# Layer 1's modulation summed on VectorE in the dense stage, its last batch combined between the projections

**Profiler page.** How to read it: one execution, slowest core, us unless ns; L and a number is a source line. 1 busy time by engine, 2 the same in 40 slices (tenths; PEclk the granted TensorE clock), 3 DMA queues, 4 the chain that set the end, 5 groups by cost and what they waited for, 6 DMA issues and landing times.

```text
span 1384.6 us, 19502 instructions
## 1 busy us (share of the span) xinstructions
PE 1300.9 (94%) x6279; PEld 1030.6 (74%) x6279; DVE 1033.3 (75%) x1434; ACT 875.6 (63%) x1347; POOL 33.5 (2%) x53
## 2 busy tenths in 40 slices
PE   4999889999989998869999999999999999999996
PEld 1886667777768866648878788788788788887884
DVE  5745664444355446679999899899999998998997
ACT  2645543343335465357877877777878778778784
POOL 0000000000000000000000000000000000000000
PEclk9999989999999996869999999999999999999998
DMA  9967835877643570349999999999999999999990
GB/s 366 382 260 278 302 135 181 312 263 271 241 166 140 197 304 1 129 167 370 372 381 369 375 377 365 365 389 376 372 370 374 376 371 375 371 361 362 384 390 31
DMA packets 66291, 414.32 MB, mean 299 GB/s; under 512 B 6976, under 2 KB 13376, under 8 KB 19264
## 3 DMA queue, kind: packets, MB, share of 16 engines
q1 hardware_dynamic: 63664, 404.22, 76.5%
q0 software_dynamic: 2304, 8.39, 1.6%
q10 hardware_dynamic: 272, 1.05, 0.2%
HBM read 404.46 MB, written 9.18 MB: 299 GB/s over the span
## 4 chain that ended last, share of the span: by engine, by line
PE 79%; issue 10%; DVE 5%; ACT 2%; DMA 2%; SPq 1%; DVEq 0%; ACTq 0%; POOL 0%; POOLq 0%
PE bank L1455 23%; PE bank L1457 23%; PE bank L1456 23%; PE bank L1473 2%; DMA raw<-in_w_static 2%; PE bank L1507 2%; DVE w_lo L478 2%; PE bank L1569 2%; PE bank L1703 1%; PE bank L1598 1%; ACT w_hi L472 1%; PE bank L1582 1%; PE bank L1797 1%; PE bank L1499 0%; DVE tmp L1251 0%
## 5 line engine op out<-in xcount | busy, mean ns | idle before, releaser
L478 DVE TENSOR_TENSOR w_lo<-raw,w_hi 128x1024 fp32r<-128x1024 f32 (+2 forms) x662 | 764.1, 1207 | 126.4 <-ACT w_hi L472 117.6
L472 ACT ACTIVATE w_hi<-raw 128x1024 fp32r<-128x1024 f32 (+2 forms) x662 | 648.9, 1042 | 56.4 <-PE bank L1457 55.5
L1455 PE MATMUL bank<-w_hi,xg_hi 128*128 128x512 f32 x704 | 285.3, 405 | 4.3 <-DVE xg_lo L1365 4.3
L1457 PE MATMUL bank<-w_hi,xg_lo 128*128 128x512 f32 x704 | 277.3, 394 | 0.0
L1456 PE MATMUL bank<-w_lo,xg_hi 128*128 128x512 f32 x704 | 276.0, 392 | 0.0
L1455 PE MATMUL bank<-w_hi,TH 128*128 128x512 f32 (+2 forms) x400 | 156.8, 392 | 3.7 <-ACT TH L682 2.2
L1455 PEld LDWEIGHTS bank<-w_hi,xg_hi 128*128 128x128 f32 x704 | 132.9, 189 | 29.4 <-issue 4.7
L1457 PEld LDWEIGHTS bank<-w_hi,xg_lo 128*128 128x128 f32 x704 | 132.6, 188 | 29.1
L1457 PE MATMUL bank<-w_hi,TL 128*128 128x512 f32 (+2 forms) x400 | 153.6, 384 | 0.0
L1456 PE MATMUL bank<-w_lo,TH 128*128 128x512 f32 (+2 forms) x400 | 153.6, 384 | 0.0
L1456 PEld LDWEIGHTS bank<-w_lo,xg_hi 128*128 128x128 f32 x704 | 133.1, 189 | 25.4
(11 more groups left out here) (287 smaller groups left out, 1175.4 us busy)
## 6 DMA issues: line engine op xcount, KB each, us to landing
raw<-in_w_moe SPq DMA_DIRECT2D x264, 1024.0 KB, 5.1
raw<-in_w_static SPq DMA_DIRECT2D x103, 1024.0 KB, 6.6
raw<-in_w_static SPq DMA_DIRECT2D x8, 576.0 KB, 6.5
raw<-in_w_static SPq DMA_DIRECT2D x4, 768.0 KB, 15.7
y_scr<-consts SPq DMA_DIRECT2D x4, 512.0 KB, 9.0
results<-y_scr SPq DMA_DIRECT2D x4, 512.0 KB, 7.3
x<-in_x SPq DMA_DIRECT2D x1, 1024.0 KB, 7.8
gate_a<-in_b_ada SPq DMA_DIRECT2D x2, 512.0 KB, 8.9
```

Of the source, the lines that this page charges most:

```text
L472: nc.scalar.activation(w_hi[:, u.hi_slot, hs], raw[:, u.slot, cs], ACT.Copy).then_inc(hi_ready, 1)
L478: nc.vector.tensor_tensor(w_lo[:, u.slot, cs], raw[:, u.slot, cs], w_hi[:, u.hi_slot, hs].bitcast(F32), ALU.subtract).then_inc(lo_ready, 1)
L1455: nc.tensor.matmul(dst, hi, wh, start=first, stop=False)
L1457: return nc.tensor.matmul(dst, lo, wh, start=False, stop=last)
```

**Starting point.**

| | before |
|---|---|
| time, median of 3 | 1386.49 us |
| the profiled execution: time / span | 1386.45 / 1384.6 us |
| mean granted TensorE clock | 0.965 |
| busy, share of the span | PE 94%, DVE 75%, ACT 63%, POOL 2% |
| DMA, mean over the span | 299 GB/s |
| in the dense stage, 240 to 300 us | PE 60.00 of 60 us, DVE 26.07, ACT 21.97, clock 1.00, 304 GB/s |
| 300 to 350 us | PE 50.00 of 50 us, DVE 23.89, ACT 19.01, clock 1.00, 249 GB/s |
| layer 1's projections, 430 to 440 us | PE 10.00 of 10 us, DVE 4.88, clock 1.00 |
| a unit's first two products of 512 columns in the chain of waits at 321 us | 0.23 us each |
| the groups of a modulation unit's matmuls | 384 passes in all, eight a unit, 593 ns median each, overlapping |

**Computes.**

```python
def reference(...):
    cond = silu(c)                                  # (1, 1024)
    for l in range(2):
        mod = cond @ w_ada[l] + b_ada[l]            # 1024 -> 6 * 1024
        sh_a, sc_a, gt_a, sh_f, sc_f, gt_f = split(mod)
        h = rms_norm(x, g_attn[l]) * (1 + sc_a) + sh_a
        x = x + (1 + gt_a) * token_mixer(h, ...)    # projections, two attentions, output projection
        h = rms_norm(x, g_ffn[l]) * (1 + sc_f) + sh_f
        y = swiglu(h, ...) if l == 0 else moe_ffn(h, ...)   # dense, then top 2 of 8 experts
        x = x + (1 + gt_f) * y
    return rms_norm(x, g_final)
```

**Modification.** All 24 units of layer 1 are now summed by VectorE in the dense stage: the first pass of a batch multiplies the unit by the condition's column, the next seven multiply and add to an accumulator of 128x2048 f32 in SBUF. The accumulators overlay buffers that are unused there; batches 0 and 1 share one. A point is half a block, and `ADA_DENSE` gives the units at each. The order of the batches is 0, 2, 1. `ada_combine` contracts the accumulator over the partitions: 16 matmuls of one column for the columns, one 128x128 by 512 for half a gate. Batch 2 is combined behind the projection groups 1, 2 and 3 of layer 1, and the second attention has no units, combines or takes. SyncE releases a buffer of such a unit by VectorE's count.

```diff
@@ -72,8 +72,10 @@
 
 
 ADA_UNITS = 8
-ADA_ATTENTION = {0: (2, 2, 1, 1, 1, 1, 0, 0, 0, 0, 2, 2, 1, 1, 1, 1), 1: (1,) * 8}
-ADA_DENSE = {5: 2, 6: 2, 7: 2, 8: 1, 9: 1, 13: 2, 14: 2, 15: 2, 16: 1, 17: 1}
+ADA_ATTENTION = {0: (2, 2, 1, 1, 1, 1, 0, 0, 0, 0, 2, 2, 1, 1, 1, 1), 1: ()}
+ADA_DENSE = {0: 1, 1: 1, 2: 2, 3: 1, 4: 1, 5: 1, 6: 1, 7: 1, 8: 1, 9: 2, 10: 1, 11: 1, 12: 1, 13: 1, 14: 2, 15: 2, 16: 2, 17: 2}
+
+ADA_VECTOR = ((1, 0), (1, 2), (1, 1))
 
 
 def ada_in_attention(l):
...
@@ -89,7 +91,7 @@
 
     out, k = {}, 0
     for point, n in ADA_DENSE.items():
-        out[point] = [(1, i // ADA_UNITS, i % ADA_UNITS) for i in range(k, k + n)]
+        out[point] = [(*ADA_VECTOR[i // ADA_UNITS], i % ADA_UNITS) for i in range(k, k + n)]
         k += n
     return out
 
...
@@ -159,8 +161,12 @@
     N_SPLIT = len(split_units)
 
     done_of, at = [], 0
-    for _, _, split in UN:
-        at += 2 if split else 1
+    vector_unit = {}
+    for n, (name, _, split) in enumerate(UN):
+        if name[0] == "ada" and name[1:3] in ADA_VECTOR:
+            vector_unit[n] = len(vector_unit) + 1
+        else:
+            at += 2 if split else 1
         done_of.append(at)
     FFN = ffn_order()
     UPP = len(FFN)
...
@@ -240,6 +246,8 @@
         xn = at_offset("xn", [P, TILES, D], F32, mT_at)
         dT = sb("dT", [P, 2, 2, NB])
         row = at_offset("row", [P, SEQ], F32, mT_at + 16384)
+        acc_a, acc_b = at_offset("acc_a", [P, UNIT], F32, mT_at + 16384), at_offset("acc_b", [P, UNIT], F32, mT_at + 24576)
+        acc_of_batch = {(1, 0): acc_a, (1, 1): acc_a, (1, 2): acc_b}
         qk_at = top[0]
         qfull = sb("qfull", [P, TILES, MLA_HEADS * MD])
         kfull = sb("kfull", [P, TILES, MLA_HEADS, MD])
...
@@ -490,8 +499,9 @@
         WO_STEPS = (11, 12, 13)
         H_WO = [split_of[("wo", l, 0, 0)] for l in range(DEPTH)]
 
-        DENSE_STAGES = {1: (0, 2, 2), 3: (0, 2, 3), 11: (1, 0, "cols"), 19: (1, 1, "cols"), 21: (1, 1, 0)}
-        DENSE_TAKES = {1: (0, 2, 2), 2: (0, 2, 3), 6: (1, 0, "cols"), 10: (1, 1, "cols")}
+        IN_STAGES = {(1, 1): (1, 2, "cols"), (1, 2): (1, 2, 2), (1, 3): (1, 2, 3)}
+        DENSE_STAGES = {1: (0, 2, 2), 3: (0, 2, 3), 9: (1, 0, "cols"), 19: (1, 1, "cols"), 21: (1, 1, 0)}
+        DENSE_TAKES = {1: (0, 2, 2), 2: (0, 2, 3), 5: (1, 0, "cols"), 10: (1, 1, "cols")}
 
         block = ctx.enter_context(nc.Block())
 
...
@@ -528,11 +538,13 @@
 
                     sp.wait_ge(x_added, WO_ADDED[0][1])
                     sp.dma_start(gate_a[:], b_ada[1:2, 2 * D:3 * D].broadcast_to([P, D])).then_inc(gate_a_row, 16)
-                if name == ("wo", 1, 0, 0):
+                if name == ("uq", 1, 0):
                     sp.wait_ge(x_added, FFN_ADDED)
                     sp.dma_start(gate_f[:], b_ada[1:2, 5 * D:6 * D].broadcast_to([P, D])).then_inc(gate_f_row, 16)
 
-                if n >= RAW:
+                if n - RAW in vector_unit:
+                    sp.wait_ge(ada_summed, vector_unit[n - RAW])
+                elif n >= RAW:
                     sp.wait_ge(unit_done, done_of[n - RAW])
                 sp.dma_start(raw[:, n % RAW, 0:c],
                              w_static[offset[n]:offset[n] + P * c].rearrange("(p c) -> p c", p=P)).then_inc(raw_loaded[n % RAW], 16)
...
@@ -1119,8 +1129,7 @@
                             ins = nc.vector.scalar_tensor_tensor(dst, b[:, hh * P:(hh + 1) * P], rec_lam[:, s, hh:hh + 1], dst, ALU.mult, ALU.add)
                         ins.then_inc(o_ready, 1)
 
-                takes = ({7: (0, 1, "cols"), 8: (0, 1, 0), 9: (0, 1, 1), 18: (0, 2, "cols")} if l == 0 else
-                         {9: (1, 2, "cols"), 10: (1, 2, 2), 11: (1, 2, 3)})
+                takes = {7: (0, 1, "cols"), 8: (0, 1, 0), 9: (0, 1, 1), 18: (0, 2, "cols")} if l == 0 else {}
                 for s in range(NS + 3):
                     S = NS * l + s
                     if s < NS:
...
@@ -1175,6 +1184,8 @@
                 for gi in range(5):
                     for i in (3, 4):
                         dve_lo(dve, split_unit(h0 + 2 * gi + i))
+                    if (l, gi) in IN_STAGES:
+                        ada_take(*IN_STAGES[(l, gi)])
                     if (l, gi) == (0, 1):
                         lambda_sums()
                     if (l, gi) == (0, 2):
...
@@ -1269,6 +1280,25 @@
                 w = 2 * P * tiles
                 nc.vector.tensor_tensor(aT[tiles][1][:, j % 2, 0:w], b[:, 0:w], aT[tiles][0][:, j % 2, 0:w].bitcast(F32), ALU.subtract).then_inc(aT_lo_ready, 1)
 
+            def ada_sum(l, b, k):
+
+                u = Unit(("ada", l, b, k))
+                acc = acc_of_batch[(l, b)]
+                dve.wait_ge(raw_loaded[u.slot], u.loaded)
+                if k == 0:
+                    if (l, b) == (1, 1):
+                        dve.wait_ge(ada_comb, ada_last[(1, 0)])
+                    nc.vector.tensor_scalar(acc[:], raw[:, u.slot, :], cond[:, 0:1], None, ALU.mult).then_inc(ada_summed, 1)
+                else:
+                    dve.wait_ge(ada_summed, vector_unit[u.n] - 1)
+                    nc.vector.scalar_tensor_tensor(acc[:], raw[:, u.slot, :], cond[:, k:k + 1], acc[:], ALU.mult, ALU.add).then_inc(ada_summed, 1)
+
+            in_dense = ada_in_dense()
+
+            def sums_at(point):
+                for item in in_dense.get(point, []):
+                    ada_sum(*item)
+
             layer_attention(0)
             h0 = split_of[("A", 0)]
             for j in range(BLOCKS):
...
@@ -1277,10 +1307,12 @@
                 if j in DENSE_TAKES:
                     ada_take(*DENSE_TAKES[j])
                 dve_lo(dve, split_unit(h0 + ffn_index[("A", j)] + 3))
+                sums_at(2 * j)
                 act_part(j, 2, 0)
                 dve_lo(dve, split_unit(h0 + ffn_index[("B", j)] + 3))
                 if j:
                     dve_lo(dve, split_unit(h0 + ffn_index[("C", j - 1)] + 3))
+                sums_at(2 * j + 1)
             aT_lo_part(BLOCKS - 1, 2, 0)
             ada_take(1, 1, 0)
             gated_add(gate_f, [(b, b // 2, slice((b % 2) * NB, (b % 2 + 1) * NB)) for b in range(4)], FFN_ADDED,
...
@@ -1487,7 +1519,20 @@
 
             def ada_combine(l, b, stage):
 
-                i = ada_batches.index((l, b))
+                if (l, b) in ADA_VECTOR:
+                    acc = acc_of_batch[(l, b)]
+                    pe.wait_ge(ada_summed, vector_unit[unit_of[("ada", l, b, ADA_UNITS - 1)]])
+                    pe.wait_ge(ada_used, ada_stage[(l, b, stage)] - 1)
+                    if stage == "cols":
+                        for c in range(4):
+                            for g in range(4):
+                                ins = nc.tensor.matmul(ADA[:, 4 * c + g:4 * c + g + 1], acc[:, g * NB + c * P:g * NB + (c + 1) * P], ones[:, 0:1],
+                                                       start=True, stop=True)
+                    else:
+                        ins = nc.tensor.matmul(ADA, ones[:], acc[:, stage * NB:(stage + 1) * NB], start=True, stop=True)
+                    ins.then_inc(ada_comb, 1)
+                    return
+                i = pe_batches.index((l, b))
                 part = ada_p[:, i % 2, :]
                 if stage == "cols":
                     pe.wait_ge(ada_part, i + 1)
...
@@ -1644,6 +1688,8 @@
                         diff_fills(0, dq)
                     run_group(("in", l, gi), [Unit(("in", l, gi, kh)) for kh in range(2)], [range(4), range(4, 8)], w,
                               None if gi else "h")
+                    if (l, gi) in IN_STAGES:
+                        ada_combine(*IN_STAGES[(l, gi)])
                 diff_fills(1, dk)
 
                 for u in range(2):
...
@@ -1738,7 +1784,8 @@
 
             def dense_point(point):
                 for item in in_dense.get(point, []):
-                    ada_unit(*item)
+                    if item[0:2] not in ADA_VECTOR:
+                        ada_unit(*item)
                 if point in DENSE_STAGES:
                     ada_combine(*DENSE_STAGES[point])
 
```

More of the change, by code:

```diff
@@ L233, in build @@
         rec_lam = sb("rec_lam", [P, 16, 2])
-        region = top[0]
+        region = (top[0] + 127) // 128 * 128
         top[0] = region
@@ L352, in build @@
         ada_part, ada_comb, ada_used = sem("ada_part"), sem("ada_comb"), sem("ada_used")
-        mod_ready = sem("mod_ready")
+        mod_ready, ada_summed = sem("mod_ready"), sem("ada_summed")
         ssq_ready, pool_step, rstd_ready, xn_ready = sem("ssq_ready"), sem("pool_step"), sem("rstd_ready"), sem("xn_ready")
@@ L408, in build @@
         ada_batches = [(l, b) for l in range(DEPTH) for b in range(3)]
+        pe_batches = [b for b in ada_batches if b not in ADA_VECTOR]
         ada_gates = {0: (), 1: (0, 1), 2: (2, 3)}
@@ L648, in ada_partials @@
             def ada_partials(l, b):
-                i = ada_batches.index((l, b))
+                i = pe_batches.index((l, b))
                 act.wait_ge(unit_done, Unit(("ada", l, b, ADA_UNITS - 1)).done)
```

(9 more changed lines are left out.)

**After the run.** Change in run time: -1.1%.

The new kernel takes 1371.26 us (median of 4, 1369.95 to 1372.69), the kernel before 1386.92 us beside it: a ratio of 0.9885, 95% interval 0.987 to 0.9901, or 15.7 us less. The prediction was 1376.5 us.

A forecast was written before the change was run, and what follows sets the result against it. The prediction took TensorE to bound the kernel where the change acts. Its terms, -15.9 (dense units) + 7.2 (combines) + 1.5 (stalls) - 3 (attention), gave about -10 us: 1376.5 us, range 1369 to 1384 us.

The forecast's parts named there:

- 16 units in the dense stage are 15.9 us: Dense stage: TensorE is busy without a gap, so removing 16 modulation units at 0.99 us each saves 15.9 us.
- A column combine of 16 products takes 3.2 us instead of 0.79: Column combines on TensorE: 16 products instead of 4, 3.2 us instead of 0.79; three combines add 7.2 us.
- VectorE has room, with 1.5 us of stalls: Dense stage: 24 VectorE passes, at most 2.44 us each, fit its idle time except in blocks 7 and 8; 1.5 us stalls.
- Moving batch 2's combine and its gate halves behind the projection groups brings little: Second attention to projection gaps: TensorE is full there too, so moving the combine and two 1.05 us gate halves brings little.
- The attention gives back 3 of the 7.9 us of its units: Second attention: removing eight units saves only 3 of 7.9 us, given VectorE's close load and a possibly earlier clock fall.
- Nothing else moves: Rest of the kernel: the forecast sum has no term outside the dense stage's units and stalls, the combines and the attention.

**Why the forecast had the direction, and where its sum went wrong.**

The kernel became 15.7 us faster (1386.92 to 1371.26 us); forecast were 10 us, 1376.5 us, with 1369 to 1384 as the range. **The main cause is TensorE time taken off the path**: modulation units and their combines had stood in a queue that was full, and VectorE had the idle time for them. It shows in two halves. With batches 0 and 1 summed on VectorE and batch 2 left on TensorE the kernel took 1377.9 us, 8.4 us less than the kernel before with the new base of the buffers alone (1386.4 us); moving batch 2 as well brought it to 1371.3 us.

- *16 units in the dense stage are 15.9 us.* The direction held, and the term was a little small. A unit alone had cost 1.19 us and two in a row 2.05 us in the kernel before, with the slower first product behind them (0.43 us instead of 0.23), so the 16 are 17.1 us. But the stage gave only 7.8 us (197.5 to 189.7), as two things stood against it: the larger combines and the clock behind them.
- *A column combine of 16 products takes 3.2 us instead of 0.79.* In the dense stage it took 3.46 and 3.86 us; this term was nearly right. **What the step left out is what such a combine does to the clock**: behind each of the three, products took 0.43 us instead of 0.23, at a granted clock of one half (1.2 GHz instead of 2.4), eight, fourteen and eight of them. In the dense stage these 22 took 4.6 us more than at the full clock. With 128 columns streamed in each of the same 16 products the slow ones were gone, the dense stage took 184.9 us and the kernel 1366.4 us. So it is the single column in these products that brings the fall, not their weight loads or VectorE's work, which were the same. The Trainium skill, page "TensorE: Matmul & The Clock Gate", section "Part 1: The HAM clock gate", has the clock follow how busy the engine has been lately. By the profile's busy time the trace doesn't agree: TensorE was busy for 4.00 of 4 us in every slice around the combine, with one column as with 128, and the granted clock of the slice behind it was 0.57 with one and 1.00 with 128.
- *VectorE has room, with 1.5 us of stalls.* The room was there: a sum took 2.35 us (2.44 was the bound). The stalls were nothing: TensorE waited 1.2 us for VectorE in the dense stage, and did so in the kernel before as well.
- *Moving batch 2's combine and its gate halves behind the projection groups brings little.* Too kind by 1.4 us. In the kernel before they took 2.9 us in the attention (0.79 and twice 1.05), and with 3.2 us for the larger combine the forecast's terms make 5.3 us in the projections. These became 6.7 us longer (83.7 to 90.4): 3.46 us for the combine, 0.46 and 0.86 us for the gate halves, and the slow clock behind the combine. With the batch put back they took 83.5 us, and with 128 columns, without the slow products, 88.2 us.
- *The attention gives back 3 of the 7.9 us of its units.* **This is the step that failed most.** With its output projection the attention became 13.1 us shorter (68.3 to 55.2), where 3 us for units and 2.9 us for what was moved away make 5.9. From its first softmax to its twelfth 10 us came back (27.3 to 17.4), and the eight units, the combine and the first gate half that had stood there were 9.8 us in the kernel before: all of it came back. The forecast cut the units' part down for two reasons. That VectorE's load is close behind was right in kind: it was busy for 2.48 of 4 us at 2.89 us a step, which is 1.8 us a step, and now it is nearly full (3.90 of 4) at 1.6 to 1.7 us a step. But TensorE needs 1.90 us a step without the unit, so this load holds almost nothing back. The second reason, that the clock may fall sooner without the units, did come true, but not in every execution and for 1.6 to 3.1 us. In the first profile of the new kernel it stayed at full through these steps; in the second it fell at 497 us, and the eleven steps took 19.0 us and the stage 55.9 us. In all it fell early in three of five profiles without the units (17.4 us without a fall, 19.0, 19.0 and 20.5 us with one), and in none of the three with them. The remaining 3 us of the first profile are the second gate half and the clock: before, it fell right behind the combines, at 521 us, and now it stays at full until 530 us. A run of the kernel before with only the new base of the buffers, in which that fall stayed out, took 65.0 us there instead of 68.3.
- *Nothing else moves.* The sum passed over one line of the change, the rounding of the stage buffers' base to 128 bytes (`region = (top[0] + 127) // 128 * 128` in place of `top[0]`), which moves the stationary operands of the experts, the ones that are loaded into the array. A product of the experts follows the one before after 227.8 ns in the mean instead of 229.1; the experts have 264 units of 12 such products, which makes 4.1 us, and in the new kernel's profile they became 3.9 us shorter. In the other five profiles with the new base they took 772.3 to 772.5 us, 2.3 us less than before, as the clock fell once more, for 3.4 us, shortly before their end. Taken out of the new kernel, the rounding cost 4.4 us (1369.8 to 1374.2 us).

So the total was nearer than its terms, and that is partly luck. Against the forecast the attention gave 7.2 us more and the experts 3.9 us more; the dense stage gave 1.8 us less (7.8 instead of 9.6), the projections cost 1.4 us more (6.7 instead of 5.3), and the stretch ahead of the dense stage was 2.9 us longer.

The dense stage can be added up from the starts of the products in both profiles: -17.1 us of units, +5.7 us for two new combines in place of two old ones, +4.6 us of slow clock and, for some 720 products that follow each other about 1 ns sooner with the new base, -0.8 us (an estimate). That makes -7.6 us, and the stage shows -7.8.

What stays open: put into the kernel before alone, the new base gave 0.7 us (ratio 0.9988, 0.9975 to 1.0001), though its trace has the same steadier products. Those runs had a lower mean granted clock (mostly 0.966, against 0.971 in the kernel before), and among runs of like clock the difference is 2.5 us; why the clock was lower no run isolates. The first 212 us, where nothing is changed, were 2.9 us longer in the new kernel's profile (214.7 us), and 215.2 us in its second one; in both the clock fell once at 80 us. In the six other profiles it didn't, also not with 128 columns in the combine (212.5 us) or without the rounding (211.7 us), where the code of that stretch is the same. Whether that belongs to the new kernel or is chance isn't shown.

**What to carry to other kernels.**

In a stretch where one engine is full, what it does for a side task is worth its whole length in the chain; look there for work that another engine can take into its waits, and size it by that engine's rows. The slower product behind each piece of such work comes on top (here 0.2 us). When work is moved off TensorE, look at what is left behind in its place: here 16 products with one column left the engine "busy" in the profile and still lost the clock for what followed, and streaming 128 columns, for 0.1 us a combine, kept it. Read every line of a diff, addresses too: the base of the buffers that the experts' 3,168 products read from was worth 4.4 us when it was taken out of the new kernel.

**What the runs showed of the hardware.**

- 16 f32 products with one column each (32 passes) took 3.46 us at full clock, and the granted clock fell to half within 1.3 us of their end in all twelve such combines of five profiles; with 128 columns they took 3.57 us, and it fell behind none of the three.
- The start address of the stationary operands matters for speed: with the base of their buffers rounded up to 128 bytes, products in the experts followed each other after 227.8 ns, and without it after 229.1 to 229.2 ns, in every profile of either kind (six and two). Their moving operands lie elsewhere and kept their addresses. In the dense stage the base alone, put into the kernel before, took products whose stationary operand lies in these buffers (`dense_aT`) from 229.0 to 226.9 ns, and those whose stationary operand lies elsewhere (`TH`, `TL`) only from 228.3 to 228.1 ns. The Trainium skill, page "SBUF — State Buffer", section "Operand start alignment", asks for a multiple of the element's size; both bases keep to that, and the difference that the traces show is in time alone.
- VectorE's fused multiply and add over 2048 f32 a partition took 2349 ns, and the multiplication by a column alone 1281 ns. The Trainium skill, page "VectorE: DVE Perf Modes", section "The perf-mode tier table (the rule you actually need)", has 2293 ns for `tensor_tensor` over 2048 f32 elements and 1227 ns for `tensor_scalar`. The multiplication is a `tensor_scalar` and agrees within 5%; the fused sum is another instruction that reads two tensors, and it took 2% more than the first figure.
- Of the profiles whose second attention has no modulation units, three of five show the granted clock falling to half within 5 us of its first softmax, and its first eleven steps then took 19.0 to 20.5 us instead of 17.4; with a unit in each of eight steps it fell in none of three.
